# A depthwise convolution in 32x32 TensorE tiles, with 18 weight slots and a later place for some loads and sums

## The diff under test

The convolution's matmuls take a 32x32 tile of the array instead of a 64x64 one, so a call has 80 of them in place of 40, each on a quarter of the array's former area. One call fills h's half of four PSUM banks instead of two banks. The banded weight tile has 32 columns instead of 64, the mask and the order of the channels follow. The weight ring has 18 slots. Block 0's first half is convolved one chunk later, with its second half. The loads of the output weights and the reload of x wait until the last block's v is back (d_v[7]), not for the last convolution. The sums of squares of a finished tile's chunks 1 and 2, and their roots, are taken later in the next tile's first layer.

```diff
--- before.py
+++ after.py
@@ -35,7 +35,7 @@
 US = S + HC
 NLAY = 4
 NG = NLAY * NT
-NS = 16
+NS = 18
 
 
 LO_HN = (32, 64, 80, 96, 128)
@@ -51,7 +51,7 @@
 P_MASK = 232
 P_LOW = 233
 P_DELTA = 234
-NPRM = P_DELTA + 64
+NPRM = P_DELTA + 32
 
 OVER = 16
 BANDW = 128 + OVER
@@ -136,7 +136,7 @@
 
 
 
-CONV_AB = {(2, 1): (0, 0), (2, 2): (0, 1)}
+CONV_AB = {(2, 2): (0, 1)}
 for _e in range(3, 8):
     CONV_AB[(_e, 0)] = (_e - 2, 0)
     CONV_AB[(_e, 1)] = (_e - 2, 1)
@@ -287,7 +287,7 @@
         slot = [sb(f"slot{i}", [128, NQ, 512], BF16) for i in range(4)]
         vreg = sb("vreg", [128, 8 * TT], BF16)
         phases = sb("phases", [128, 3 * TT + 2 * 8 * US + 3 * TT], BF16)
-        cw = [sb(f"cw{i}", [128, 8 * NJ, 64], BF16) for i in range(2)]
+        cw = [sb(f"cw{i}", [128, 8 * NJ, 32], BF16) for i in range(2)]
         wr = sb("wr", [128, NS, 1024], BF16)
         sq = sb("sq", [128, NQ, 512], BF16)
         tmp = sb("tmp", [128, 3, 1024], F32)
@@ -453,15 +453,14 @@
                         q.wait_ge(v_u, EVICT[("a", g, 2, 0)])
                     else:
                         q.wait_ge(v_ph, 4 * (8 * n + e))
-                for s in range(2):
-                    for i in range(NJ):
-                        for r in range(2):
-                            for c in range(2):
-                                gr = 4 * h + 2 * s + c
-                                mm = q.matmul(out=ps[3 + 2 * r + h][64 * c:64 * c + 64, s * S + lo:s * S + S],
-                                              lhsT=cw[w][64 * r:64 * r + 64, gr * NJ + i, :],
-                                              rhs=uph[w][64 * r:64 * r + 64, gr, HC - i + lo:HC - i + S],
-                                              start=(s == 0 and i == 0), stop=(i == NJ - 1), skip_group_check=True)
+                for i in range(NJ):
+                    for r in range(4):
+                        for c in range(4):
+                            gr = 4 * h + c
+                            mm = q.matmul(out=ps[3 + r][32 * c:32 * c + 32, h * S + lo:h * S + S],
+                                          lhsT=cw[w][32 * r:32 * r + 32, gr * NJ + i, :],
+                                          rhs=uph[w][32 * r:32 * r + 32, gr, HC - i + lo:HC - i + S],
+                                          start=(h == 0 and i == 0), stop=(i == NJ - 1), skip_group_check=True)
                 if h == 1:
                     mm.then_inc(m_conv, 1)
 
@@ -634,10 +633,12 @@
                                     join(t, L, 2)
                             else:
                                 if (c, e) == (0, 0):
+                                    strips(t - 1, 4, 1)
+                                if (c, e) == (0, 1):
                                     join(t - 1, 4, 1)
-                                if (c, e) == (0, 1):
+                                if (c, e) == (2, 0):
                                     strips(t - 1, 4, 2)
-                                if (c, e) == (1, 0):
+                                if (c, e) == (2, 1):
                                     join(t - 1, 4, 2)
                     for e in range(2, NQ):
                         for c in range(3):
@@ -647,6 +648,8 @@
                             if (e, c) in STAT_AB:
                                 stat(g, STAT_AB[(e, c)])
                             if (e, c) in CONV_AB:
+                                if e == 2:
+                                    conv(g, 0, 0)
                                 conv(g, *CONV_AB[(e, c)])
                     for c in range(3):
                         for e in range(NQ):
@@ -696,12 +699,10 @@
                                 strips(t + 1, 0, 0)
                             if (c, e) == (1, 4):
                                 join(t + 1, 0, 0)
-                            if (c, e) == (2, 2):
+                            if (c, e) == (2, 3):
                                 strips(t, 4, 0)
-                            if (c, e) == (2, 5):
+                            if (c, e) == (2, 7):
                                 join(t, 4, 0)
-                            if (c, e) == (2, 7):
-                                strips(t, 4, 1)
                         else:
                             if c and e == 3:
                                 strips(t, 4, c - 1)
@@ -859,8 +860,6 @@
                         root(0, 0, 0)
                         for e in range(NQ):
                             square_x(0, 0, 1, e)
-                    elif L == 0:
-                        high(t - 1, 4, 1)
                     for c in range(3):
                         for e in range(2):
                             tanh_b(g, e, c)
@@ -882,12 +881,17 @@
                                     root(t, L, 2)
                             else:
                                 if (c, e) == (0, 0):
+                                    high(t - 1, 4, 1)
+                                if (c, e) == (0, 1):
                                     root(t - 1, 4, 1)
-                                    for k in range(NQ):
+                                    for k in range(4):
                                         square_x(t - 1, 4, 2, k)
-                                if (c, e) == (0, 1):
+                                if (c, e) == (1, 0):
+                                    for k in range(4, 8):
+                                        square_x(t - 1, 4, 2, k)
+                                if (c, e) == (2, 0):
                                     high(t - 1, 4, 2)
-                                if (c, e) == (1, 0):
+                                if (c, e) == (2, 1):
                                     root(t - 1, 4, 2)
                             if t and c == 2:
                                 head(g, e)
@@ -980,7 +984,10 @@
                             square_x(t, 4, c, e)
                         if c == 0 or not nxt:
                             high(t, 4, c)
+                        if not nxt:
                             root(t, 4, c)
+                    if nxt:
+                        root(t, 4, 0)
             for e in range(NQ):
                 square_x(NT - 1, 4, 2, e)
             high(NT - 1, 4, 2)
@@ -1125,8 +1132,6 @@
                     if g == 0:
                         low(0, 0, 0)
                         norm(0, 0, 0)
-                    elif L == 0:
-                        low(t - 1, 4, 1)
                     for c in range(3):
                         for e in range(2):
                             make_u(g, e, c)
@@ -1147,8 +1152,11 @@
                                 if (c, e) == (1, 0):
                                     norm(t, L, 2, range(4, 8))
                             else:
+                                if (c, e) == (0, 0):
+                                    low(t - 1, 4, 1)
+                                if (c, e) == (2, 0):
+                                    low(t - 1, 4, 2)
                                 if (c, e) == (0, 1):
-                                    low(t - 1, 4, 2)
                                     norm(t - 1, 4, 0, range(0, 4))
                                 if (c, e) == (1, 0):
                                     norm(t - 1, 4, 0, range(4, 8))
@@ -1205,7 +1213,7 @@
                         elif nxt:
                             if (c, e) == (1, 3):
                                 low(t + 1, 0, 0)
-                            if (c, e) == (2, 3):
+                            if (c, e) == (2, 5):
                                 low(t, 4, 0)
                             if c == 1:
                                 norm(t + 1, 0, 1, range(e, e + 1))
@@ -1254,9 +1262,9 @@
                 q.wait_ge(d_band[w], 16 * (4 * n + e // 2 + 1))
                 q.tensor_tensor(out=cw[w][:].rearrange("r g (c i) -> r g c i", i=P),
                                 in0=band[w][:].rearrange("r (g i) -> r g i", i=P).unsqueeze(2)
-                                .to_broadcast([128, 8 * NJ, 8, P]),
-                                in1=prm[:, P_DELTA:P_DELTA + 64].rearrange("r (c i) -> r c i", i=P).unsqueeze(1)
-                                .to_broadcast([128, 8 * NJ, 8, P]),
+                                .to_broadcast([128, 8 * NJ, 4, P]),
+                                in1=prm[:, P_DELTA:P_DELTA + 32].rearrange("r (c i) -> r c i", i=P).unsqueeze(1)
+                                .to_broadcast([128, 8 * NJ, 4, P]),
                                 op=ALU.mult).then_inc(g_cw, 1)
 
             def gate(g, c, i):
@@ -1337,7 +1345,7 @@
                                 store_x(t - 1, *halves[e - 2])
                             build(n, e)
 
-                    q.wait_ge(m_conv, 8 * n + 8)
+                    q.wait_ge(d_v[7], 16 * (n + 1))
                     if L == 0 and t:
                         reload_x(t, 0, 0)
                         reload_x(t, 0, 1)
@@ -1554,7 +1562,7 @@
 
 
 _h = np.arange(128)
-PERM = 64 * (_h // 32 % 2) + 32 * (_h // 16 % 2) + 16 * (_h // 8 % 2) + 8 * (_h // 64) + _h % 8
```

(7 more changed lines are left out.)

## The computation

```python
def rmsnorm(x, g):
    y = x * rsqrt(mean(x * x, -1) + 1e-6);  return y * g

def conformer_conv_branch(h, w_in, dw, dw_b, ln_g, ln_b, w_out):   # layers 0 and 2
    a, b, z = split(h @ w_in, 3)
    u = a * sigmoid(b)
    u = depthwise_causal_conv(u, dw, width=31) + dw_b              # 1024 channels
    u = layernorm(u, ln_g, ln_b)
    return (silu(u) * silu(z)) @ w_out

def multiscale_pool_branch(h, w_in, w_grp, b_grp, scale, w_out):   # layers 1 and 3
    u, z = split(h @ w_in, 2)
    d = [causal_mean(u_g, w) - u_g for w in (2, 4, 8, 16)]         # 4 groups of 256 channels
    y = (concat(d_g @ w_grp[g]) + b_grp) * scale
    return (y * silu(z)) @ w_out

def reference(x, ...):                                             # x: (2, 16384, 1024) float32
    for i in range(4):
        x = x + mixer_i(rmsnorm(x, norm_g[i]))
    return rmsnorm(x, final_g)
```

## Where the time went without the edit

| | before |
|---|---|
| median of 3 runs | 1964.02 us (1963.95 to 1974.72) |
| profiled execution, its own time | 1969.97 us |
| its span on the slowest core (core 2) | 1968.4 us |
| spans of the other cores | 1941.1 to 1958.0 us |
| mean granted clock of core 2; of the others | 0.965; 0.970 to 0.983 |
| TensorE (PE) busy | 1835.8 us, 93% |
| TensorE weight loads | 925.4 us, 47% |
| VectorE, ScalarE, GpSimd busy | 886.0, 824.5, 569.4 us |
| DMA | 233.08 MB, mean 118 GB/s |

### One profiled run, no edit

The page is one execution under the profiler, slowest core; times in us unless marked ns, Lnnn a source line. Parts: engine busy times, 40 slices in busy tenths (PEclk is TensorE's granted clock), DMA queues, the critical chain, the costliest instruction groups (busy, mean ns, idle before and its releaser), DMA issues.

```text
span 1968.4 us, 38202 instructions; the slowest of 8 cores (1941.1 to 1968.4 us)
## 1 busy us (share of the span) xinstructions
PE 1835.8 (93%) x13523; PEld 925.4 (47%) x13693; DVE 886.0 (45%) x1398; ACT 824.5 (42%) x1400; POOL 569.4 (29%) x510
## 2 busy tenths in 40 slices
PE   3899999999899989989999999998989999999996
PEld 1454445455444545434545544544544454544453
DVE  2332643633462554363363274265337236337336
ACT  4223643512554342453342366334246334246433
POOL 4133531015432105443103453011535200435100
PEclk9787899999999999989999999999999999999998
DMA  9688454479872427722214542132872111551202
GB/s 226 117 179 161 149 107 99 79 162 185 194 199 49 134 62 221 229 86 65 70 33 106 156 159 62 37 111 51 234 252 73 57 49 42 132 154 50 59 27 118
DMA packets 197240, 233.08 MB, mean 118 GB/s; under 512 B 131808, under 2 KB 142176, under 8 KB 193728
## 3 DMA queue, kind: packets, MB, share of 16 engines
q0 software_dynamic: 39888, 116.56, 23.9%
q1 hardware_dynamic: 142448, 106.66, 20.1%
q10 hardware_dynamic: 14720, 7.40, 1.5%
HBM read 179.90 MB, written 63.08 MB: 123 GB/s over the span
## 4 chain that ended last, share of the span: by engine, by line
PE 77%; DVE 8%; DMA 6%; issue 4%; ACT 3%; SPq 1%; ACTq 1%; POOL 0%; DVEq 0%; another core or an unknown queue 0%; POOLq 0%
PE ps L439 21%; PE ps L530 18%; PE ps L606 17%; PE ps L548 10%; PE ps L461 4%; DVE slot L1005 4%; DMA vt<-phases 3%; PE ps L584 2%; DMA phases<-phases 1%; DVE x L1114 1%; DVE x L1005 1%; PE ps L419 1%; PE ps L479 1%; ACT sq L723 1%; DVE tmp L1089 1%
## 5 line engine op out<-in xcount | busy, mean ns | idle before, releaser
L439 PE MATMUL ps<-slot,wr 128*128 128x512 bf16 (+3 forms) x2242 | 487.0, 372 | 20.5 <-DVE slot L1005 12.0
L530 PE MATMUL ps<-slot,wr 128*128 128x512 bf16 (+4 forms) x2252 | 483.8, 364 | 19.2 <-ACT slot L768 14.3
L439 PEld LDWEIGHTS ps<-slot,wr 128*128 128x128 bf16 x2304 | 224.4, 100 | 256.4 <-issue 55.3
L1255 POOL TENSOR_TENSOR cw<-band,prm_sb 128x2560 bf16<-128x2560 f32 x48 | 226.0, 4713 | 375.7 <-DMA band<-band 141.9
L530 PEld LDWEIGHTS ps<-slot,wr 128*128 128x128 bf16 x2304 | 219.4, 99 | 212.9 <-issue 33.2
L768 ACT ACTIVATE slot<-ps 128x512 bf16<-128x512 f32 (+4 forms) x288 | 157.2, 551 | 274.3 <-PE ps L530 255.2
L1019 DVE SCALAR_TENSOR_TENSOR phases<-tmp,ps 128x512 bf16<-128x512 f32 (+2 forms) x144 | 91.4, 636 | 339.6 <-PE ps L439 276.2
L1114 DVE TENSOR_TENSOR x<-x,ps 128x512 f32<-128x512 f32 (+1 forms) x288 | 176.5, 624 | 147.8 <-PE ps L606 147.2
L606 PE MATMUL ps<-vreg,wr 128*128 128x512 bf16 (+3 forms) x1152 | 233.4, 362 | 9.5 <-DVE x L1114 5.7
L548 PE MATMUL ps<-wr,slot 128*128 128x512 bf16 (+1 forms) x1032 | 235.4, 379 | 6.6 <-DVE slot L1005 5.7
L1244 POOL DMA_DIRECT2D wr<-wbf x192 | 104.3, 544 | 464.6 <-PE ps L606 214.3
(11 more groups left out here) (70 smaller groups left out, 1243.3 us busy)
## 6 DMA issues: line engine op xcount, KB each, us to landing
wr<-wbf POOLq DMA_DIRECT2D x192, 256.0 KB, 3.4
wr<-w POOLq DMA_DIRECT2D x116, 256.0 KB, 7.7
wbf<-wr SPq DMA_DIRECT2D x96, 256.0 KB, 6.9
wr<-wps POOLq DMA_DIRECT2D x48, 256.0 KB, 4.1
vt<-phases SPq DMA_DIRECT2D x32, 352.0 KB, 4.5
vreg<-vt SPq DMA_DIRECT2D x32, 352.0 KB, 3.9
phases<-phases SPq DMA_DIRECT2D x208, 44.0 KB, 3.2
x<-x POOLq DMA_DIRECT2D x8, 1024.0 KB, 13.2
```

Source lines behind the costliest of these rows:

```text
L439: mm = q.matmul(out=o[:, lo:N[c]], lhsT=wr[:, w, k * 128:k * 128 + 128], rhs=hn(g, c)[:, k, lo:], start=(k == 0), stop=(k == NQ - 1))
L530: mm = q.matmul(out=o[:, lo:N[c]], lhsT=wr[:, w, k * 128:k * 128 + 128], rhs=hn(g, c)[:, k, lo:], start=(k == 0), stop=(k == NQ - 1))
L1255: q.tensor_tensor(out=cw[w][:].rearrange("r g (c i) -> r g c i", i=P), in0=band[w][:].rearrange("r (g i) -> r g i", i=P).unsqueeze(2) .to_ ...
```

## Measured

Run time went down by 1.2%.

| | before | after |
|---|---|---|
| median | 1963.99 us | 1945.9 us |
| ratio, with its 95% interval | 1 | 0.9882 (0.9835 to 0.993) |
| profiled execution, its own time | 1969.97 us | 1949.63 us |
| span of the slowest core; median over the cores | 1968.4; 1953.6 us | 1948.1; 1931.4 us |
| TensorE busy on the slowest core | 1835.8 us | 1831.0 us |

What follows compares the result with a forecast made beforehand. The prediction took TensorE to set the time, busy for 1835.8 of 1968.4 us. Its terms, 13 us for convolution calls, 8 for later sums and 5 for builds and slots, sum to 26 us less: 1938 us, range 1900 to 1995.

Steps and rivals of the forecast that it cites:

- A shorter call of the convolution: TensorE's convolution: a call of 80 matmuls takes 0.75 us instead of 0.89, over 96 calls 13 us less.
- The pace read from the first 50 ns of a burst: TensorE's convolution bursts: some 4.5 ns an instruction, so 160 weight loads and matmuls take 0.73 us.
- the 0.15 us of filling and draining: TensorE's convolution call before: 0.89 us is 0.73 us of streaming plus some 0.15 us of filling and draining.
- Later sums: TensorE's waits for squares (34.6 us in all): taking the finished tile's sums later should return about 8 us.
- Shorter builds and two slots: Builds of 4.7 us each, halved, and two more weight slots: together about 5 us returned.
- The wait of TensorE for ScalarE's gate output: One of the TensorE waits that the reordering was said to bear on, 14.3 us before.

## Looking back

### Why the prediction was right in its total and wrong in its terms

The kernel got 1.2% faster because the last block's v no longer shares the DMA engines with the output weights and the reload of x. Before, its 352 KB took 21.1 us to be written while 6.9 MB of loads ran; VectorE waited for it, then ScalarE for VectorE, then TensorE, 5 to 6 us in each of two z stages (layer 0 of tiles 1 and 2), with its granted clock falling behind the gap. With these loads released by the last convolution again, and nothing else put back, the changed kernel took 1967.25 us (ratio to the kernel before 0.9979 instead of 0.9882), and the two stages took 57.0 and 55.6 us instead of 47.2 and 45.9. The 32x32 tiles work against it. The new order of loads, sums and the first convolution call without them took 1931.79 us (0.9801), and the tiles without the new order 1978.42 us (1.0038).

- **Total.** Forecast were 1938 us, a range of 1900 to 1995 and faster as the likeliest side; 1945.9 us is inside. That it came near is luck: the three terms were 13 us for shorter convolution calls, 8 for the later sums and 5 for shorter builds and two more slots. Of these the first and third together turned out a loss of 8 to 11 us, and the largest gain, about 19 us by the later loads, was in none of them.
- **A shorter call of the convolution: forecast 0.75 us instead of 0.89, 13 us in all.** A call is the run of convolution matmuls for one half block, 80 of 32x32 now and 40 of 64x64 before. More than four tiles do run at once, but the pace of issue then binds: where it isn't paused, a call takes 0.84 us in the chain of waits instead of 0.89 (0.67 instead of 0.72 from the first start to the last), and 96 x 0.05 is 5 us. The pace read from the first 50 ns of a burst, 4.5 ns an instruction, was good (0.667 us over 160 is 4.2 ns). The mistake was to take 0.75 us for the whole call: 160 x 4.5 ns are 0.72 us already (the prediction has 0.73), and the 0.15 us of filling and draining that it had found before belong on top.
- **Later sums: forecast 8 us.** The waits for squares fell by 10.1 us (34.6 to 24.5) and two output stages (layer 3 of tiles 0 and 1) got 4.7 and 4.6 us shorter, so the reading of the row was right. With the sums early again the two stages went back up, but the kernel took 1946.43 us (0.9899): 0.2% in the whole time, within the noise of some 0.6%, so the 8 us are neither shown nor excluded.
- **Shorter builds and two slots: forecast 5 us.** With 16 slots the changed kernel took 1940.42 us (0.9857), so the slots show no gain. GpSimd's busy time fell by 108.7 us. TensorE's wait for its builds was 3.3 us before (12.4 in the new order with 64x64 tiles, slowest core) and isn't in the list after, so the shorter builds may have returned some of the 5 us; the tiles as a whole cost more than they brought.
- **The order of the loads had no term.** The wait of TensorE for ScalarE's gate output (14.3 us) was named, but not followed to the DMA behind it. The writing of v to DRAM ("DMA vt<-phases") has 3% of the span in the chain of waits before and isn't among the first lines after; that was the sign.

What stays open: how the 1.0% of the loads divides between the output weights and the reload of x. In layer 2, where only weights are loaded, the z stages of tile 1 take 46.6 us with the loads early and 46.5 with them late, and those of tile 2 take 46.0 with either, which points to x. In tile 0, where no x is reloaded, they are longer with the loads early (54.5 against 50.6 us in layer 0, 51.6 against 48.4 in layer 2), so the weights may have a part; the two were not run apart. Of the 2.0% that the new order earns with 64x64 tiles, the loads account for some 1.0%; how the rest divides between the later sums and the first convolution call, which is made later, was not measured.

### What to carry to other kernels

A reload that isn't needed soon should wait for the small transfers that the critical engine needs next: look in the chain of waits for a short DMA that lands far later than its median (21.1 us against 4 to 5), and at what else was on the DMA engines. Before splitting TensorE's work into more, smaller matmuls, count the instructions as well as the columns: at 160 in 0.7 us they outran their own supply here, and the profile showed this as "issue" inside a burst. A change of several parts should be taken apart even if it wins; here the new order alone (0.9801 of the time before) beats the whole (0.9882).

### What the runs showed of the hardware that I had not expected

- TensorE started a matmul of 32x32 with 176 columns every 8.4 ns over a burst, with one weight load each (0.667 us over 79 intervals), and one of 64x64 every 18.5 ns (0.72 over 39). The Trainium skill, "TensorE: Matmul & The Clock Gate", section "Wait — 56ns, not 53.3ns?", says that starts never come closer than about 25 ns, however few the columns. Across tiles of the array, the measurement decides against it: 8.4 ns.
- TensorE's instructions came in packets of 256 (29,696 records and 116 packets on a core before, 37,376 and 146 after), and TensorE came to the end of them inside bursts. A packet that ended at 730.03 us let it go on at 731.53, 1.5 us later, with no other DMA near it. So such a pause doesn't need a crowded DMA engine; in the busiest stretches, at the start, single pauses were longer (3.1 to 4.9 us).
- Matmuls on about nine 32x32 tiles ran at once on the mean, by an estimate (5.9 / 0.67), those of one row group with a different stream each: the measured 0.67 us for 80 matmuls compares with 80 x 176 columns at 2.4 GHz = 5.9 us one after the other. Sixteen at once would take a faster pace of starts than the 8.4 ns measured.
